# Four norms taken by token tile, with the next step's first matrix products on tile 0 while tile 1 is normed

### Which function is being tuned?

```python
def rms_norm_2(x, g):
    xf = x.astype(jnp.float32)
    y = xf * lax.rsqrt(jnp.mean(xf * xf, axis=-1, keepdims=True) + RMS_EPS)
    return y.astype(x.dtype) * g
...
def conv_ffn(h, w_up, cw, cb, w_down):
    gu = causal_dwconv(h @ w_up, cw, cb)
    g, u = jnp.split(gu, 2, axis=-1)
    return (jax.nn.gelu(g, approximate=True) * u) @ w_down
...
    for l in range(DEPTH):
        h = rms_norm_2(x, norm_mix_pre[l])
        z = h @ w_in[l]
        ...          # convolution, attention, spatial gating and pooling on parts of z
        y = jnp.concatenate([y_conv, y_nsa, y_sgu, y_pool], axis=-1) @ w_out[l]
        x = x + rms_norm_2(y, norm_mix_post[l])
        h = rms_norm_2(x, norm_ffn_pre[l])
        y = conv_ffn(h, ffn_up[l], ffn_conv_w[l], ffn_conv_b[l], ffn_down[l])
        x = x + rms_norm_2(y, norm_ffn_post[l])
```

### What was edited?

The norms 6 to 9 are taken by tile: the gain is multiplied into `xn` by VectorE from rows that are broadcast ahead of time (`gains`), four chunks of a tile are transposed into one bank, and high and low parts are made for four chunks of one tile at once. In the first step of a mixer (`first_tiles`) and of a conv feed-forward (`first_wide`), TensorE multiplies tile 0 by all four quarters, with tile 1's transposes between, and then tile 1. The four quarters of that step have high-part buffers of their own (`w_x`), so ScalarE makes them in the stage before, ahead of the post-norm; GpSimd makes two of the four low parts. The tail is 4 quarters in two feed-forwards (`ffn3`, `ffn4`) and 2 in the mixers; in the mixers the whole of quarter 5 goes ahead of the tail.

```diff
+TILED = {6: BASE["mix0"], 7: BASE["ffn4"], 8: BASE["mix1"], 9: BASE["ffn5"]}
+TILED_Q = {_q + _r: _r for _q in TILED.values() for _r in range(4)}
+POOL_Q = sorted([BASE[_f] + 4 * _j + 5 for _f in ("ffn4", "ffn5") for _j in range(UPS)] + [_q for _q, _r in TILED_Q.items() if _r >= 2])
+TAIL_FFN = {3: 4, 4: 4}
+TAIL_MIX = 2
...
+        w_x = over("w_x", slab_at["arena"] + FC * T, [P, 4, QUARTER], F32R)
+        def w_of(q):
+            return w_x[:, TILED_Q[q], :] if q in TILED_Q else w_hi[:, q % SPLITS, :]
...
+            def norm_half(m, tt, half):
+                pe.wait_ge(xn_ready, 4 * m + 2 * tt + half + 1)
+                for c in range(4):
+                    at = (4 * half + c) * P
+                    mm = nc.tensor.transpose(ps[:, 2 + 2 * tt + half, c * P:(c + 1) * P], xn[:, tt, at:at + P], ident)
+                mm.then_inc(norm_T, 1)
+            def first_tiles(m, bank):
+                q, done = TILED[m], 48 + 4 * (m - 6)
+                def three(kk, tt):
+                    (hi, lo), ts, dst = weights(q + kk // 2, kk % 2), slice(tt * P, (tt + 1) * P), ps[:, bank + tt, :]
+                    nc.tensor.matmul(dst, h_lo[:, kk, ts], hi, start=(kk == 0), stop=False)
+                    nc.tensor.matmul(dst, h_hi[:, kk, ts], lo, start=False, stop=False)
+                    return nc.tensor.matmul(dst, h_hi[:, kk, ts], hi, start=False, stop=(kk == KC - 1))
+                norm_half(m, 0, 0)
+                norm_half(m, 0, 1)
+                pe.wait_ge(norm_hi, done + 1)
...
+                pe.wait_ge(norm_lo, done + 2)
+                for kk in range(4, KC):
+                    if kk % 2 == 0:
+                        low_part(q + kk // 2, None, 0)
+                    if kk == 6:
+                        norm_half(m, 1, 0)
+                    three(kk, 0)
+                norm_half(m, 1, 1)
+                for kk in range(KC):
+                    if kk % 4 == 0:
+                        pe.wait_ge(norm_lo, done + 3 + kk // 4)
+                    mm = three(kk, 1)
+                    if kk % 2 == 1:
+                        mm.then_inc(quarter_done, 1)
+            def first_wide(m, banks):
+                q, done = TILED[m], 48 + 4 * (m - 6)
+                def both(kk, tt):
+                    hi, ts = weights(q + kk // 2, kk % 2)[0], slice(tt * P, (tt + 1) * P)
+                    for b in range(4):
+                        nc.tensor.matmul(ps[:, banks[b], :].rearrange("p (w t) -> p w t", w=2)[:, :, ts], hi[:, b * P:(b + 1) * P], h_both[:, :, kk, ts],
+                                         start=(kk == 0 and tt == 0), stop=False)
+                norm_half(m, 0, 0)
+                norm_half(m, 0, 1)
+                for kk in range(KC):
+                    if kk % 4 == 0:
+                        pe.wait_ge(norm_lo, done + 1 + kk // 4)
...
+                    both(kk, 0)
+                norm_half(m, 1, 1)
+                for kk in range(KC):
...
+                    both(kk, 1)
+                    lo = weights(q + kk // 2, kk % 2)[1]
+                    for b in range(4):
+                        mm = nc.tensor.matmul(ps[:, banks[b], T:2 * T], lo[:, b * P:(b + 1) * P], h_hi[:, kk, :], start=False, stop=(kk == KC - 1))
...
                 out_chunk(4)
-                down_last(BASE[f"mix{l}_out"], KC, lambda k, tt: h_parts(MIX_CHUNKS[k], tt), DOWN_BANK, (6, conv_out, l + 1))
+                out_chunk(5)
+                down_last(BASE[f"mix{l}_out"], KC, lambda k, tt: h_parts(MIX_CHUNKS[k], tt), DOWN_BANK, (6, conv_out, l + 1), TAIL_MIX)
...
+                    if q in TILED_Q:
+                        act.wait_ge(quarter_done, q - TILED_Q[q] - 4)
...
+            def norm_tiled(m):
...
+                nc.scalar.activation(warm[:, :], eps_col, ACT.Sqrt)
+                act.wait_ge(x_ready, 2 * (m - 1) + 1)
+                tick.mark(nc.scalar.activation(xn[:, 0, :], x[:, 0, :], ACT.Square, scale=D ** -0.5, accum_out=ms[:, 0:1]))
...
-                split(q0 + UPQ + 5, q0 + UPQ + DOWNQ + LEAD - 2)
+                split(q0 + UPQ + 5, q0 + UPQ + DOWNQ + 4)
...
-                split(q0 + 23, q0 + 24 + LEAD - 2)
+                split(q0 + 24, q0 + 24 + 4)
...
+            def scaled(m, tt):
+                dve.wait_ge(ms_ready, 2 * m + tt + 1)
+                tick.mark(v.reciprocal(rstd[:, tt:tt + 1], rms[:, tt:tt + 1]))
+                dve.wait_ge(mix_in, 64)
+                tick.settle()
+                for half in (slice(0, 512), slice(512, D)):
+                    v.scalar_tensor_tensor(out=xn[:, tt, half], in0=x[:, tt, half], scalar=rstd[:, tt:tt + 1], in1=gains[:, m - 6, half],
+                                           op0=ALU.mult, op1=ALU.mult).then_inc(xn_ready, 1)
+            def low(m, tt, half):
+                dve.wait_ge(norm_hi, 48 + 4 * (m - 6) + 2 * tt + half + 1)
+                at = (slice(4 * half, 4 * half + 4), slice(tt * P, (tt + 1) * P))
+                v.tensor_tensor(h_lo[:, at[0], at[1]], ps[:, 2 + 2 * tt + half, :].rearrange("p (c t) -> p c t", c=4), h_hi[:, at[0], at[1]],
+                                ALU.subtract).then_inc(norm_lo, 1)
...
+                root(0)
+                gained(0, 0, D)
+                add(0, 0, D)
+                root(1)
+                gained(1, 0, 512)
+                add(1, 0, 512)
...
+                scaled(m, 0)
+                gained(1, 512, D)
+                if m % 2 == 1:
+                    low(m, 0, 0)
+                add(1, 512, D)
+                if m % 2 == 0:
+                    low(m, 0, 0)
+                low(m, 0, 1)
+                scaled(m, 1)
+                low(m, 1, 0)
+                low(m, 1, 1)
```

More of the change, by code:

```diff
@@ L125 @@
 COLS, NCOLS = {}, 0
[L126 removed]
+for _name, _n in [("mod_b", LAYERS * 72), ("norm_g", LAYERS * 24), ("c", KC),
                   ("conv_w", LAYERS * TAPS * 2), ("conv_b", LAYERS * 2), ("conv_g", LAYERS * 2), ("conv_lb", LAYERS * 2),
@@ L131 @@
     NCOLS += _n
[L132 removed]
+NCOLS0 = COLS["conv_w"]
 ROWS, NROWS = {}, 0
@@ L356, in norm_at @@
         def norm_at(m, c):
-            first = (4, 5, 6, 7, 2, 3) if m in (2, 5) else (6, 7, 2, 3, 4, 5) if m in (7, 9) else (2, 3, 6, 7, 4, 5)
+            first = (4, 5, 6, 7, 2, 3) if m in (2, 5) else (2, 3, 6, 7, 4, 5)
             return first[c if c < 6 else c - 2], c // 6 * T
@@ L411, in split, with split_ahead @@
                         step(PEEL + r, it)
+            def split_ahead(m):
+                for q in (TILED[m] + 2, TILED[m] + 3):
+                    pool.wait_ge(w_hi_ready, q + 1)
+                    slot, cs = (q // 2) % SLOTS, slice((q % 2) * QUARTER, (q % 2 + 1) * QUARTER)
+                    nc.gpsimd.tensor_tensor(ring_lo[:, slot, cs], ring[:, slot, cs], w_of(q), ALU.subtract).then_inc(w_lo_pool, 1)
             def mod_load(q, r):
@@ L453, in _ @@
             split(4)
+            split_ahead(8)
+            split_ahead(9)
             split(5)
@@ new lines, in first_tiles @@
+            def first_tiles(m, bank):
[8 more added lines that the diff above has]
+                pe.wait_ge(norm_hi, done + 1)
+                for kk in range(4):
+                    if kk % 2 == 0:
+                        low_part(q + kk // 2, None, 0)
+                    hi, lo = weights(q + kk // 2, kk % 2)
+                    nc.tensor.matmul(ps[:, bank, :], h_hi[:, kk, 0:P], lo, start=(kk == 0), stop=False)
+                    nc.tensor.matmul(ps[:, bank, :], h_hi[:, kk, 0:P], hi, start=False, stop=False)
+                pe.wait_ge(norm_lo, done + 1)
+                for kk in range(4):
+                    nc.tensor.matmul(ps[:, bank, :], h_lo[:, kk, 0:P], weights(q + kk // 2, kk % 2)[0], start=False, stop=False)
+                pe.wait_ge(norm_lo, done + 2)
+                for kk in range(4, KC):
+                    if kk % 2 == 0:
+                        low_part(q + kk // 2, None, 0)
+                    if kk == 6:
[8 more added lines that the diff above has]
+                        mm.then_inc(quarter_done, 1)
@@ L570, in down, with down_last @@
                 quarter(q + kk, None, 0, lhs, lambda i, tt: ps[:, bank + 2 * tt + i, :], lambda i: kk == 0, lambda i: kk == count - 1, kk == count - 1)
-            def down_last(q, count, parts, bank, late=None):
-                tail = range(count - TAIL, count)
+            def down_last(q, count, parts, bank, late=None, length=TAIL):
+                tail = range(count - length, count)
                 def three(kk, tt, i):
@@ L1037, in out_chunk @@
                     down(BASE[f"mix{l}_out"], kk, KC, lambda k, tt: h_parts(MIX_CHUNKS[k], tt), DOWN_BANK)
-                for r in range(4):
-                    part(0, r, bA)
+                first_tiles(6 + 2 * l, bA)
                 part(1, 0, bC)
@@ L1210, in norm_parts, with high @@
                     if c == 3:
                         split(NORM_AT[m] + LEAD - 1, NORM_AT[m] + LEAD)
+            def norm_tiled(m):
+                def high(tt, half):
```

(47 more changed lines are left out.)

110 lines of the change are left out of this document (54 added, 56 removed).

### Where does the old version spend its time?

The page is one execution under the profiler, slowest core; times in us unless marked ns, Lnnn a source line. Parts: engine busy times, 40 slices in busy tenths (PEclk is TensorE's granted clock), DMA queues, the critical chain, the costliest instruction groups (busy, mean ns, idle before and its releaser), DMA issues.

```text
span 1877.3 us, 28432 instructions
## 1 busy us (share of the span) xinstructions
PE 1784.2 (95%) x9778; PEld 1493.4 (80%) x9778; DVE 1461.4 (78%) x2268; ACT 1051.6 (56%) x1602; POOL 131.3 (7%) x170
## 2 busy tenths in 40 slices
PE   5999999899999999999999999999889998979998
PEld 4888777798888887788877788878678887768886
DVE  6888798688889887868666666567779966978994
ACT  5554465655446553555555555554776646666663
POOL 1101011001111010000000000000012200002210
PEclk9999999999999999999999999999999999999999
DMA  9878666467888877445540455554145554325553
GB/s 384 333 280 305 240 247 213 146 235 276 283 286 300 284 277 264 166 179 179 180 155 1 152 193 191 182 210 158 68 182 194 187 187 153 109 90 179 182 197 113
DMA packets 63777, 382.03 MB, mean 204 GB/s; under 512 B 7153, under 2 KB 7409, under 8 KB 27586
## 3 DMA queue, kind: packets, MB, share of 16 engines
q1 hardware_dynamic: 42912, 300.96, 44.9%
q0 software_dynamic: 20208, 78.79, 11.6%
q10 hardware_dynamic: 578, 1.22, 0.2%
HBM read 379.90 MB, written 1.05 MB: 203 GB/s over the span
## 4 chain that ended last, share of the span: by engine, by line
PE 73%; DVE 14%; issue 6%; ACT 5%; DVEq 1%; DMA 1%; SPq 0%; ACTq 0%
PE ps L561 17%; PE ps L478 11%; PE ps L480 10%; PE ps L479 10%; PE ps L563 9%; DVE ring_lo L1621 3%; DVE wb L1920 2%; PE ps L582 1%; PE ps L584 1%; PE ps L583 1%; DVE wa L1909 1%; PE ps L609 1%; PE ps L837 1%; PE ps L866 1%; PE ps L850 1%
## 5 line engine op out<-in xcount | busy, mean ns | idle before, releaser
L1621 DVE TENSOR_TENSOR ring_lo<-ring,w_hi 128x1024 fp32r<-128x1024 f32 x534 | 666.5, 1265 | 253.7 <-ACT w_hi L1136 252.2
L1136 ACT ACTIVATE w_hi<-ring 128x1024 fp32r<-128x1024 f32 x556 | 579.2, 1057 | 446.7 <-PE ps L480 265.9
L561 PE MATMUL ps<-h_both,w_hi 128*128 128x512 f32 x1984 | 698.3, 397 | 0.0
L563 PE MATMUL ps<-h_both,ring_lo 128*128 128x256 f32 x1984 | 557.3, 281 | 0.0
L561 PEld LDWEIGHTS ps<-h_both,w_hi 128*128 128x128 f32 x1984 | 373.1, 188 | 89.1
L563 PEld LDWEIGHTS ps<-h_both,ring_lo 128*128 128x128 f32 x1984 | 375.6, 189 | 0.0
L478 PE MATMUL ps<-w_hi,h_both 128*128 128x512 f32 x580 | 234.7, 405 | 7.6 <-DVE h_both L2354 3.4
L480 PE MATMUL ps<-w_hi,h_both 128*128 128x512 f32 x580 | 227.9, 393 | 0.0
L479 PE MATMUL ps<-ring_lo,h_both 128*128 128x512 f32 x580 | 227.8, 393 | 0.0
L478 PE MATMUL ps<-w_hi,hid_lo 128*128 128x512 f32 x456 | 180.2, 395 | 1.4 <-DVE ring_lo L1621 1.3
L480 PE MATMUL ps<-w_hi,hid_hi 128*128 128x512 f32 x456 | 177.6, 389 | 0.0
(11 more groups left out here) (357 smaller groups left out, 2128.2 us busy)
## 6 DMA issues: line engine op xcount, KB each, us to landing
ring<-in_stream SPq DMA_DIRECT2D x276, 1024.0 KB, 4.8
arena<-in_mod POOLq DMA_DIRECT2D x128, 512.0 KB, 5.8
arena<-in_mod SPq DMA_DIRECT2D x14, 512.0 KB, 13.7
gate<-in_wide POOLq DMA_DIRECT2D x3, 1536.0 KB, 10.3
arena<-in_nsaw POOLq DMA_DIRECT2D x2, 1072.0 KB, 9.0
ring<-in_stream SPq DMA_DIRECT2D x4, 512.0 KB, 15.0
arena<-in_konst POOLq DMA_DIRECT2D x1, 1295.5 KB, 8.6
arena<-in_mixw POOLq DMA_DIRECT2D x2, 576.0 KB, 10.0
```

Source lines behind the costliest of these rows:

```text
L561: nc.tensor.matmul(ps[:, banks[b], :].rearrange("p (w t) -> p w t", w=2), hi, h_both[:, :, 2 * r + i, :], start=(r == 0 and i == 0), stop= ...
L563: mm = nc.tensor.matmul(ps[:, banks[b], T:2 * T], lo, h_hi[:, 2 * r + i, :], start=False, stop=(r == 3 and i == 1))
L1136: nc.scalar.activation(w_hi[:, q % SPLITS, :], ring[:, half % SLOTS, (q % 2) * QUARTER:(q % 2 + 1) * QUARTER], ACT.Copy).then_inc(w_hi_rea ...
L1621: v.tensor_tensor(ring_lo[:, slot, cs], ring[:, slot, cs], w_hi[:, q % SPLITS, :], ALU.subtract).then_inc(w_lo_ready, 1)
```

### What were the times without the change?

| what | value |
|---|---|
| time, median of 3 (lowest to highest) | 1880.98 us (1876.84 to 1881.36) |
| profiled execution: time / span | 1879.0 us / 1877.3 us |
| TensorE busy | 1784.2 us, 95% of the span |
| VectorE busy | 1461.4 us, 78% |
| ScalarE busy | 1051.6 us, 56% |
| GpSimd busy | 131.3 us, 7% |
| chain that ended last | TensorE 73%, VectorE 14%, issue 6%, ScalarE 5% |

### What was predicted before the run?

TensorE bounds the kernel and waits at the norms; norm 6 gains 1.5 to 2 us, norm 8 1 to 2, norms 7 and 9 between 1 lost and 1.5 gained. Sum 3 to 5 us of 1880.98: 1877 us, range 1869 to 1885.

### What happened to the run time?

The edit hardly moved the run time (+0.3%).

The changed kernel takes 1886.47 us (median of 9 runs, 1884.33 to 1889.48) against 1880.81 us for the kernel before (9 runs, 1876.40 to 1882.88). The ratio is 1.003 with a 95% interval of 1.002 to 1.0039: slower, by about 5.7 us. The two profiled executions lie further apart, 1877.3 us and 1886.4 us of span, so what follows adds up to 9.1 us and not to 5.7 us.

The account below looks back on a forecast made before the run.

Parts of the forecast that it names:

- the products are as many columns as before: All changed first steps: product columns stay unchanged, so only waiting and half-clock time can go.
- half of what is won at norms 7 and 9 would be won at the slow clock: Norms 7 and 9: half of the 2.5 us earlier start of the first product is at the slow clock.
- the first product could start 2.5 us earlier: Norms 7 and 9: products start after 8 transposes, not 16, and tile 0 is scaled before tile 1's last update.
- The delay by ScalarE's four copies: Norms 7 and 9: four high parts, not two, ahead of table load and post-norm's square delay tile 0's chain about 1.5 us.
- time at the slow clock to shrink: Around the norms: with product columns unchanged, half-clock time can go; granted clock after a 4.80 us wait is 0.50.
- between 1 us lost and 1.5 us gained: Norms 7 and 9: net outcome forecast after the earlier first product, the slow clock and the delay of tile 0's chain.
- the 2.1 us nearly vanish: Norm 6: a tail of 4 starts the update about 1.4 us earlier; TensorE's 2.1 us loss shrinks, gaining 1.5 to 2 us.
- 1 to 2 us: Norm 8: gain from a first product 2 to 3 us earlier, less 1.1 us of transposes moved behind it.
- strongest way to slower: Norms 7 to 9: eight-quarter ring, late high parts, post-norm about 3 us later, about 1887 us; slower by over 0.3%: 0.13.

### Why was the prediction wrong?

The forecast was 1877 us, 3 to 5 us gained; the kernel lost 5.7 us (1886.47 against 1880.81 us). The forecast's own terms, added up with norms 7 and 9 as one, give 1.5 to 5.5 us gained. There are two main causes, and the traces price both; the two profiled executions lie 9.1 us apart. The unchanged steps behind the first steps of the conv feed-forwards run at a slower pace, which is 4.0 us of the 9.1 us. And at norms 7 and 9 the first step, counted from the last product ahead of the norm, ends 3.2 and 2.5 us later than before.

**The first steps' new order slows the steps behind them.** The prediction took it that the products are as many columns as before, so that only waits and time at the slow clock can change. That step failed. The tile-first order in the conv feed-forwards is a chain of products of 256 columns, 120 ns each, and TensorE goes from it into unchanged pairs of 512 and 256 columns at 353.3 ns a pair, where both traces before have 346.7 ns. That is 4.0 us of the 9.1 us between the traces. With nothing but such a chain put at the end of the first steps of the kernel before, its trace shows 346.7 ns ahead of the chain and 353.3 ns everywhere behind it, and the two conv feed-forwards are 4.0 us longer; timed, it is slower by 2.6 us (ratio 1.0012, interval 1.0001 to 1.0023), about half of the loss, with an interval from almost none of it to most. The chain itself costs 0.4 us more in each first step (96 products at 120 ns against 32 pairs at 346.7 ns).

**The waits ahead of the transposes did not shrink: 16.5 us before, 18.0 us after.** The prediction saw that they bound these stretches, and that half of what is won at norms 7 and 9 would be won at the slow clock. It was wrong about what stands ahead of them:

- Norms 7 and 9, "the first product could start 2.5 us earlier": it started 8.12 and 8.17 us behind the last product, before 8.16 us. The delay by ScalarE's four copies was named and well sized (1.35 us measured, 1.5 us forecast). The 2.5 us were there too: 1.94 us by scaling tile 0 ahead of tile 1's second update and 0.8 us by eight transposes ahead of the first product instead of 16. Not counted was the mixers' shorter tail, which gives tile 0's chain 1.38 us less work to hide behind (six products of 0.23 us). The wait is 4.80 us before, plus 1.38, plus 1.35, less 1.94 us: 5.59 us, as measured at norm 7 (5.67 us at norm 9), and the transposes gave the 0.8 us back. With the tail put back alone the wait was 4.23 us, but the kernel was not measurably faster (1885.31 us): in return for the shorter tail TensorE's wait of 1.46 us for the convolution's part, ahead of the tail, had gone away, which the prediction had not counted either.
- What grew at norms 7 and 9 therefore lies behind the first product. The prediction took time at the slow clock to shrink, and there it grew: the products and transposes from the first product on ran at the lower clock (0.50) for 5.9 and 3.7 us, before for 2.1 and 1.5 us. An estimate from these rows: half of the extra time, 1.9 and 1.1 us, the chain's 0.4 us and eight transposes of 0.108 us that now stand behind the first product, 0.9 us, make 3.2 and 2.4 us. The stretches grew by 3.2 and 2.5 us; "between 1 us lost and 1.5 us gained" was too narrow.
- Norm 6, "the 2.1 us nearly vanish": 2.40 us. GpSimd's two subtractions fell on VectorE's additions to x, which took 2.75 and 2.16 us instead of 1.23 and 0.69 us, and the 3 us stand on the chain to tile 0. This was not seen at all. With these subtractions moved to VectorE the wait was 0.12 us, but TensorE then waited 1.64 us for the low parts, and the stretch took as long as before (15.12 against 15.14 us). The Trainium skill, SBUF — State Buffer, section "SBUF: two separate sides", says that GpSimd and a VectorE instruction with two SBUF inputs take turns at one pair of ports, each holding it for a whole instruction. The trace agrees: beside GpSimd only the additions, with two SBUF inputs, were stretched; the instructions between them, which read PSUM, kept 1.22 and 0.68 us. Of the 1.6 us by which norm 6's stretch grew, 1.1 us need not be the change: the kernel before, run once more, took 16.25 us there when its clock fell, and 15.14 us when it did not.
- Norm 8, "1 to 2 us" gained: 0.8 us in the profiled execution, and that is in part luck. The first product started 6.10 us behind the last one, before 8.13 us. But in four traces with this code at norm 8, of the changed kernel and of three runs that changed it elsewhere, the stretch from the last product ahead of the norm to the end of the first step took 18.44, 18.48, 19.48 and 19.67 us, against 19.25 and 19.27 us in the two traces before, and the granted clock of the 5 us from the first transpose on was 0.69, 0.70, 0.51 and 0.50. The shortest and the longest of the four:

```profile
1571.70:1576.70 5.00, 5.00 (x19) 4.20 (x20) 4.58 (x8) 2.13 (x6) 0.00 (x0) 0.69 0.35 149
```

```profile
1571.10:1576.10 5.00, 5.00 (x16) 4.09 (x17) 4.58 (x8) 2.14 (x6) 0.00 (x0) 0.50 0.28 116
```

Part of the gain of the longer tail ahead of norm 8 was lost because the last two copies waited for weights and the post-norm's square stood behind them.

ScalarE's rows after, ahead of norm 8 (start, duration, idle before):

```profile
1561.43 2.01 ACT L1232 ACTIVATE w_x<-ring 128x1024 fp32r<-128x1024 f32 x2 [1.94 <-DMA ring<-in_stream]
1563.46 1.28 ACT L1661 ACT_TABLE_LOAD   x1
...
1564.86 1.01 ACT L1663 ACTIVATE xn<-ps 128x1024 f32<-128x1024 f32 x1
```

Tile 0's last product had ended about 2.9 us before that square (24 products of 0.23 us, 5.5 us, ahead of the last at 1567.38).

The prediction's strongest way to slower named this chain, a ring that holds only eight quarters, late high parts and a late post-norm, and its time, 1887 us, is what came. That the number fits is in part chance, for the slower pace is not in it. Its mechanism was right for norm 8 (2.9 us late) and came to 1.35 us at norms 7 and 9, but it is not the whole: with two of the four copies left out at norms 7 to 9 (a part of the computation with them) and GpSimd kept out of norm 6 the kernel took 1883.52 us, still slower than before, at 353.3 ns a pair.

Multiplying tile 0 first was not the mistake. With norms by tile, but all transposes ahead of the products in the conv feed-forwards, the kernel took 1892.71 us, because TensorE then waited 3.29 us more for tile 1 at each of norms 7 and 9. What was given for it, the copies and low parts ahead of the norms and the chain of 256-column products, cost more than it brought.

### What carries over to other kernels?

Before work is moved ahead of a chain, follow that chain back to the engine that starts it and count what the moved work puts in front of it there; here four copies at norms 7 and 9 and two subtractions at norm 6 stood in it. When a wait is compared by its distance from the last product, check that this product has not itself moved: the shorter tail added 1.4 us to two waits and took 1.46 us from two others. Before a gain or loss of 1 us in one trace is put down to a change, see whether a second trace of the same code has the same granted clock there. And compare the spacing of instructions in stages that were not changed: 2% of pace over a long stage weighs as much as a stall that one can see.

### What did the hardware show that was not expected?

- **A pace that is carried over.** The same pairs of products of 512 and 256 columns run at 346.7 or at 353.3 ns for a whole stage of 100 us and more, at the full clock and with no wait in it. Behind a chain of 256-column products (120 ns each) it was 353.3 ns in every trace, and with the chain put into the kernel before the pairs ahead of it still took 346.7 ns. Behind pairs that began at the lower clock it was 346.7 ns seven times, where the clock rose within the longer product, and 353.3 ns once, where it rose within the shorter. Four products of 512 columns in between did not change it. What in TensorE keeps it was not found. The Trainium skill, TensorE: Matmul & The Clock Gate, section "LDWEIGHTS (loading the stationary operand)", gives a weight load a time in ns of its columns divided by 1.2; an estimate from it for 128 columns is 107 ns. The trace agrees for transposes of 128 columns, each with a load of its own, which stand 108 ns apart at the full clock; products of 256 columns, also with a load each, stand 120 ns apart. What a load takes by itself no row shows, and whether loads have to do with the pace that is kept afterwards no run shows.
- **GpSimd stretches VectorE's instructions with two SBUF inputs.** Besides the additions at norm 6, a subtraction of 128x1024 took 3.42 us instead of 1.22 us and an addition 1.89 us instead of 1.23 us, when lighter copies let GpSimd start earlier at norm 7.
